# Expert results go back to the tokens by products with weighted 0/1 matrices, a block of eight for each group of places, inside the loop over the places

### What is the reference?

```python
g_sel = one_hot(argmax(h @ w_group_router), 4)          # one of 4 groups
top_v, top_i = top_k(h @ w_expert_router within it, 2)  # two of its 4 experts
w_all = softmax(top_v) * g_p at those two, else 0       # (tokens, 4, 4)
for gi in range(4):
    y = y + einsum('bsef,efd->bsd',
                   silu(h @ w_e1[gi]) * (h @ w_e3[gi]) * w_all[:, :, gi, :, None], w_e2[gi])
x = x + g2 * y
```

### What does the change do?

The places are put in groups: a wide place alone, two of 64 rows together, so that a group fills up to 128 partitions; there are ten groups. VectorE makes for each group a matrix (tokens x rows) that holds a token's weight at its row and zero elsewhere, TensorE turns it, ScalarE copies it, and eight products with the group's results, one for each 128 columns of the model width, give their part of the sum for all 384 tokens. VectorE adds each product into `xT`. The block of a group stands right behind the input products of the place two after the group's last; the block of the last group stands at the end of the layer. The stores of results, the indirect gathers, the scaling, the turning back and the work on the slots of the last two experts are taken out, and so is the zero fill of the HBM tensor of results. The order of the free places is slightly changed, so that places of 64 rows stand in pairs. The second part of a wide place's output product moves from bank 6 to bank 1.

```diff
-RANK_AT = (3, 4, 5, 6, 7, 0, 8, 1, 9, 2, 10, 11, 12)
+RANK_AT = (3, 4, 5, 6, 0, 7, 8, 1, 9, 10, 2, 11, 12)
...
+def _groups():
+    groups, i = [], 0
+    while i < NE:
+        n = 1 if wide(i) else 2
+        groups.append(tuple(range(i, i + n)))
+        i += n
+    return groups
+TAIL_BANKS = (0, 1, 2, 3, 4, 6, 7, 0)
+GROUPS = _groups()
+GROUP_OF = {i: (g, j) for g, some in enumerate(GROUPS) for j, i in enumerate(some)}
+GROUP_AT = {some[-1] + 2: g for g, some in enumerate(GROUPS[:-1])}
+def products_to(g):
+    return KD * (g + 1)
...
-        x_y = [scr[0:CAP, KD * CAP + i * D:KD * CAP + (i + 1) * D] for i in range(2)]
-        x_pair = scr[:, KD * CAP:KD * CAP + D]
+        x_y = [scr[:, KD * CAP + i * D:KD * CAP + (i + 1) * D] for i in range(2)]
+        x_pair = x_y[(len(GROUPS) - 1) % 2]
...
+                def turn_pick(g):
+                    rows_ = P if len(GROUPS[g]) == 2 else CAP
+                    pe.wait_ge(pick_ready.sem, pick_ready.at(l, g + 2))
+                    if g:
+                        pe.wait_ge(out_used.sem, out_used.at(l, KD + products_to(g - 1)))
+                    for t in range(NT):
+                        mm = pe.transpose(bank(7)[0:rows_, tok(t)], last_pick[:, t * P:t * P + rows_], ident)
+                    mm.then_inc(pick_turned.sem, 1)
+                def back_product(g, n, to):
+                    some = GROUPS[g]
+                    rows_ = P if len(some) == 2 else CAP
+                    if n == 0:
+                        pe.wait_ge(pickT_ready.sem, pickT_ready.at(l, g + 1))
+                        last = parts_to(NE - 1) + 2 if some[-1] == NE - 1 else parts_to(some[-1] + 1)
+                        pe.wait_ge(xy_ready.sem, xy_ready.at(l, last))
+                    if n >= 2 and some[-1] < NE - 1:
+                        pe.wait_ge(out_used.sem, out_used.at(l, KD * (g + 1) + n - 1))
+                    if n == KD - 1 and some[-1] == NE - 1:
+                        pe.wait_ge(out_used.sem, out_used.at(l, KD * (g + 1) + 1))
+                    pe.matmul(bank(to)[:, 0:T], x_y[g % 2][0:rows_, n * P:(n + 1) * P], last_pickT[0:rows_], start=True,
+                              stop=True, skip_group_check=True).then_inc(out_done.sem, 1)
...
+                    if e in GROUP_AT:
+                        for n in range(KD):
+                            back_product(GROUP_AT[e], n, 6 + n % 2)
...
-                    if e == 0:
-                        pe.wait_ge(pick_ready.sem, pick_ready.at(l, 2))
-                        for t in range(NT):
-                            mm = pe.transpose(bank(7)[:, tok(t)], last_pick[:, tok(t)], ident)
-                        mm.then_inc(rank_done.sem, 1)
+                    if e + 1 in GROUP_AT:
+                        turn_pick(GROUP_AT[e + 1])
...
-                def turn_back(n, t):
-                    pe.matmul(back_bank(n)[:, tok(t)], y_a[t][:, n * P:(n + 1) * P], ident, start=t == 0, stop=False,
-                              is_transpose=True, skip_group_check=True)
+                turn_pick(len(GROUPS) - 1)
                 project(NE - 1, 0)
-                for t in range(2):
-                    pe.wait_ge(mix_ready.sem, mix_ready.at(l, t + 1))
-                    for n in range(KD - 2):
-                        turn_back(n, t)
-                pe.wait_ge(mix_ready.sem, mix_ready.at(l, NT))
                 for n in range(KD):
-                    pe.wait_ge(xy_ready.sem, xy_ready.at(l, parts_to(NE - 1) + 1 + n // 4))
-                    for t in range(0 if n >= KD - 2 else 2, NT):
-                        turn_back(n, t)
-                    pe.matmul(back_bank(n)[:, 0:T], x_pair[:, n * P:(n + 1) * P], last_pickT, start=False, stop=True,
-                              skip_group_check=True).then_inc(out_done.sem, 1)
+                    back_product(len(GROUPS) - 1, n, TAIL_BANKS[n])
...
+                def copy_pick(g):
+                    rows_ = P if len(GROUPS[g]) == 2 else CAP
+                    ac.wait_ge(pick_turned.sem, pick_turned.at(l, g + 1))
+                    ac.activation(last_pickT[0:rows_], bank(7)[0:rows_, 0:T], ACT.Copy).then_inc(pickT_ready.sem, 1)
...
-                def store_rows(i):
-                    ac.wait_ge(xy_ready.sem, xy_ready.at(l, parts_to(i + 1)))
-                    rows_ = CAP if wide(i) else BIG
-                    ac.dma_start(ys_d[bass.ds(first_of.get(i, i) * CAP, rows_), :], x_y[i % 2][0:rows_])\
-                      .then_inc(y_stored[i % 2].sem, 16)
...
-                def scale_back(t):
-                    ac.wait_ge(back_in[t].sem, back_in[t].at(l, 32))
-                    ac.activation(y_a[t], y_a[t], ACT.Identity, scale=rt[:, 91 + t:92 + t]).then_inc(scaled_back.sem, 1)
-                scale_back(0)
-                scale_back(1)
...
+                step(ve.tensor_tensor(pairs, along(rank), down(cc("rank_at")), ALU.is_equal))
+                chain.settle()
+                for c, of in enumerate((rk, rw)):
+                    for t in range(NT):
+                        step(ve.tensor_tensor(place_room, pairs, along(of[:, t, FREE.start:FREE.stop]), ALU.mult))
                         chain.settle()
-                        step(ve.tensor_reduce(gden, sel[:, :, :], AX.X, ALU.add))
+                        step(ve.tensor_reduce(one_of[c][:, t, FREE.start:FREE.stop], place_room, AX.X, ALU.add))
...
+                def make_pick(g):
+                    if g:
+                        ve.wait_ge(pick_turned.sem, pick_turned.at(l, g))
+                    for j, i in enumerate(GROUPS[g]):
+                        width = CAP if wide(i) else BIG
+                        for t in range(NT):
+                            if i in FREE:
+                                place_, weight = (of[:, t, i:i + 1] for of in one_of)
+                            else:
+                                place_, weight = (of[:, t, i:i + 1] for of in (rk, rw))
+                            o = ve.tensor_scalar(last_pick[:, t * P + BIG * j:t * P + BIG * j + width], cc("iota", 0, width),
+                                                 place_, weight, ALU.is_equal, ALU.mult)
+                    o.then_inc(pick_ready.sem, 1)
+                def add_back(g, n, to):
+                    ve.wait_ge(out_done.sem, out_done.at(l, KD * (g + 1) + n + 1))
+                    for c, s in enumerate((CTX, LAT)):
+                        o = ve.scalar_tensor_tensor(xT[:, n, s], bank(to)[:, s], mod[:, 40 + n, c:c + 1],
+                                                    xT[:, n, s], ALU.mult, ALU.add)
+                        if c == 0:
+                            step(o)
+                    o.then_inc(out_used.sem, 1)
...
-                for e in range(NE - 1):
+                for e in range(NE):
                     open_hidden(e)
+                    if e in GROUP_AT:
+                        for n in range(KD):
+                            add_back(GROUP_AT[e], n, 6 + n % 2)
+                    if e + 1 in GROUP_AT:
+                        make_pick(GROUP_AT[e + 1])
                     if e >= 1:
                         keep_out(e - 1)
-                open_hidden(NE - 1)
-                keep_out(NE - 2)
+                make_pick(len(GROUPS) - 1)
...
-                for t in range(NT):
-                    ve.wait_ge(scaled_back.sem, scaled_back.at(l, t + 1))
-                    ve.scalar_tensor_tensor(y_a[t], y_b[t], rt[:, 94 + t:95 + t], y_a[t], ALU.mult, ALU.add)\
-                      .then_inc(mix_ready.sem, 1)
                 for n in range(KD):
-                    ve.wait_ge(out_done.sem, out_done.at(l, KD + n + 1))
-                    for c, s in enumerate((CTX, LAT)):
-                        o = ve.scalar_tensor_tensor(xT[:, n, s], back_bank(n)[:, s], mod[:, 40 + n, c:c + 1],
-                                                    xT[:, n, s], ALU.mult, ALU.add)
-                        if c == 0:
-                            step(o)
-                    o.then_inc(out_used.sem, 1)
-                ve.wait_ge(out_used.sem, out_used.at(l, 2 * KD))
+                    add_back(len(GROUPS) - 1, n, TAIL_BANKS[n])
...
-                gp.wait_ge(slot_ready.sem, slot_ready.at(l, 3))
-                for s in y_stored:
-                    gp.wait_ge(s.sem, s.at(l, s.per_layer))
-                for t in range(NT):
-                    for k, to in enumerate((y_a[t], y_b[t])):
-                        gp.indirect_dma_start(
-                            to, None, ys_d, bass.IndirectOffsetOnAxis(slot_back[:, k * NT + t:k * NT + t + 1], 0),
-                            bounds_check=NE * CAP - 1, oob_is_err=False).then_inc(back_in[t].sem, 16)
```

More of the change, by code:

```diff
@@ L227, in part_before, with wide_before @@
     return parts_to(j) + n + 1
+def _groups():
[11 more added lines that the diff above has]
+    return KD * (g + 1)
+def wide_before(i):
+    return max((j for j in range(i) if wide(j)), default=None)
 def rows_loaded(i):
@@ L317, in hybrid_step @@
```

(100 more changed lines are left out.)

### Where does the old version spend its time?

How to read it: one execution, slowest core, us unless ns; L and a number is a source line. 1 busy time by engine, 2 the same in 40 slices (tenths; PEclk the granted TensorE clock), 3 DMA queues, 4 the chain that set the end, 5 groups by cost and what they waited for, 6 DMA issues and landing times.

```text
span 1847.4 us, 24946 instructions
## 1 busy us (share of the span) xinstructions
PE 1742.3 (94%) x9874; PEld 1073.5 (58%) x9874; DVE 821.3 (44%) x1896; ACT 441.8 (24%) x954; POOL 118.8 (6%) x160
## 2 busy tenths in 40 slices
PE   6999999999999998999889999999999999799986
PEld 3445656588877683333335556666888877433332
DVE  1296464465543353111133965635655445411113
ACT  3311334343100121101043124433421112211102
POOL 0000201000000021000020021000000002100002
PEclk8999999999999998999989999999999999899998
DMA  9672192331466668999971312313313336899995
GB/s 403 228 280 93 54 399 97 114 138 72 174 261 228 260 280 342 421 420 424 426 281 73 144 55 94 141 61 114 114 69 118 109 138 251 343 421 422 423 425 213
DMA packets 57749, 421.34 MB, mean 228 GB/s; under 512 B 7088, under 2 KB 8256, under 8 KB 33568
## 3 DMA queue, kind: packets, MB, share of 16 engines
q1 hardware_dynamic: 40032, 369.36, 50.4%
q0 software_dynamic: 9632, 33.07, 4.9%
q10 hardware_dynamic: 7968, 17.31, 2.4%
HBM read 386.12 MB, written 31.49 MB: 226 GB/s over the span
## 4 chain that ended last, share of the span: by engine, by line
PE 80%; DMA 14%; DVE 3%; issue 1%; ACT 1%; SPq 0%; POOL 0%; DVEq 0%
PE psum L962 19%; PE psum L1239 19%; PE psum L1228 9%; DMA ring<-we_in 8%; PE psum L1415 7%; PE psum L965 7%; DMA ytok<-we_in 3%; PE psum L1447 3%; PE psum L882 2%; DMA ring<-wch_in 2%; PE psum L940 1%; PE psum L1422 1%; PE psum L1314 1%; PE psum L1193 1%; PE psum L1058 1%
## 5 line engine op out<-in xcount | busy, mean ns | idle before, releaser
L962 PE MATMUL psum<-hT,ring 128*128 128x384 f32 x1088 | 363.9, 489 | 0.1
L962 PEld LDWEIGHTS psum<-hT,ring 128*128 128x128 f32 x1088 | 202.9, 190 | 141.2 <-issue 12.4
L1228 PE MATMUL psum<-pc,ring 128*128 128x384 f32 x512 | 175.7, 486 | 0.0
L1239 PE MATMUL psum<-hT,ring 128*128 128x192 f32 x768 | 143.0, 329 | 1.8 <-ACT vals L1621 1.8
L2750 DVE TENSOR_TENSOR ytok<-pc,psum 128x256 f32<-128x256 f32 (+1 forms) x32 | 14.5, 455 | 286.9 <-ACT pc L1920 286.9
L1239 PEld LDWEIGHTS psum<-hT,ring 128*128 128x128 f32 x768 | 126.1, 190 | 18.6 <-issue 9.6
L2121 DVE SCALAR_TENSOR_TENSOR pc<-pc,par 128x384 f32<-128x384 f32 x240 | 127.2, 610 | 0.0
L965 PE MATMUL psum<-ring,hT 128*128 128x512 f32 x288 | 125.2, 593 | 0.0
L1228 PEld LDWEIGHTS psum<-pc,ring 128*128 128x128 f32 x512 | 94.4, 190 | 51.9
L1415 PE MATMUL psum<-ring,scr 128*64 128x512 f32 x384 | 91.9, 634 | 18.6 <-DMA ring<-we_in 14.4
L1617 ACT ACTIVATE pc<-psum 128x384 f32<-128x384 f32 x72 | 35.3, 491 | 292.2 <-PE psum L962 292.2
(11 more groups left out here) (449 smaller groups left out, 2561.3 us busy)
## 6 DMA issues: line engine op xcount, KB each, us to landing
ring<-we_in SPq DMA_DIRECT2D x32, 2048.0 KB, 28.0
pc<-we_in SPq DMA_DIRECT2D x28, 2048.0 KB, 26.9
ring<-wch_in SPq DMA_DIRECT2D x18, 2048.0 KB, 8.2
ring<-wgate_in SPq DMA_DIRECT2D x16, 2048.0 KB, 8.3
ring<-wmod_in SPq DMA_DIRECT2D x18, 1024.0 KB, 6.2
pc<-wmod_in SPq DMA_DIRECT2D x24, 768.0 KB, 7.7
ring<-wbr_in SPq DMA_DIRECT2D x16, 1024.0 KB, 4.9
late_room<-we_in SPq DMA_DIRECT2D x10, 1536.0 KB, 26.4
```

Source lines behind the costliest of these rows:

```text
L962: mm = pe.matmul(F[:, 0:T], wv[:, k, n * P:(n + 1) * P], hT[:, k, :], start=k == 0, stop=k == KD - 1)
L1228: mm = pe.matmul(bank(7)[:, 0:T], wv[:, c, (n % 4) * P:(n % 4 + 1) * P], pc[:, MERGE_SLOT[i], c, :], start=c == 0, stop=c == 3)
L1239: mm = pe.matmul(to, weights[:, k, :], tokens[:, k, :], start=opens and k == 0, stop=k == 3, skip_group_check=True)
```

### What were the times without the change?

| what | value |
|---|---|
| median of 3 runs | 1851.46 us (1849.49 to 1853.06) |
| the profiled execution, its own time | 1849.1 us |
| its span | 1847.4 us |
| granted TensorE clock, mean over the span | 0.978 |
| TensorE busy | 1742.3 us (94%) |
| VectorE busy | 821.3 us (44%) |
| ScalarE busy | 441.8 us (24%) |
| DMA moved | 421.34 MB |
| input products of a place of 64 rows (32 matmul instructions, L1415) | 7.09 us, 9.49 us for the last place |

### Did it help?

The kernel now needs 4.2% more time.

| | before | after |
|---|---|---|
| median | 1850.47 us (1849.3 to 1853.06, 4 runs) | 1928.53 us (1927.61 to 1929.69, 4 runs) |
| ratio | | 1.042, 95% interval 1.0402 to 1.0438 |
| span of the profiled execution | 1847.4 us | 1925.7 us |
| granted TensorE clock, mean | 0.978 | 0.985 |
| TensorE busy | 1742.3 us | 1839.4 us |

The changed kernel is 78 us slower. In its page (PE, PEclk and DMA are shares of 40 slices, as before; a slice is now 48 us) TensorE stands at 9 in the expert stages from 722 to 963 us and from 1637 to 1878 us, and the DMA row falls from 9 to 3 or 4 at 915 us and at 1829 us, long before the stages end: the weights are there early. L1456 is the input product, which was L1415; L1441 is the product that returns results.

The account below looks back on a forecast made before the run. The prediction held the expert stage bound by weight streaming, with TensorE almost level, so added blocks would make TensorE the limit: 1851.5 + 124 - 28 - 8 - 2 = 1937 us, taken as 1935, range 1908 to 1958 us.

Parts of the forecast that it names:

- TensorE can take in about 28 us before it alone bounds the stage: Expert stage: input products waited only 28.3 us for weights in both layers, so TensorE has room for about that much more.
- One block costs 6.9 us: Expert-stage block: 1.1 + 6 x 0.76 + 0.65, near 6.3 us, plus 0.6 us for three transposes; eighteen give 124 us.
- the pace of 0.76 us a chunk: Inside a block: VectorE's two-instruction addition takes 4.53 us for six chunks, and TensorE with two banks follows it.
- The weight waits come back, and 8 us of slowed input products: Expert stage: 28.3 us of weight waits return, and three or four slowed input products (9.49 against 7.09 us) go, 8 us.
- the second term: Input products slowed after weight waits: three or four of these go, giving back 8 us.
- One microsecond at the end of each layer: Layer end: gathered rows, scaling and twelve transposes leave the path, but the last pick is late; only 1 us per layer gained.
- The removed VectorE instructions give nothing: Before the loop: the removed small VectorE instructions run beside the first input products, so removing them gains nothing.
- The rival of the forecast: Expert stage: products fill TensorE gaps, store and gather bytes were the true limit, 1840 us; chance of over 0.2% faster 0.03.

### Why was the prediction right?

The forecast was 1935 us with a range of 1908 to 1958 us; the kernel took 1928.5 us, against 1850.5 us before.

**The main cause.** TensorE was already the second limit of the expert stages, close behind the weights, and the change puts 144 products of 128x384 into its stream there, 18 blocks of eight. Each product is followed by its addition on VectorE. With the blocks alone left out of the changed kernel it took 1825.1 us. With all products put in but no additions it took 1901.1 us. With both it is 1928.5 us. So the products cost 76 us net, the additions and the waiting for them 27 us, and the rest of the change (no stores, no gathers, a new end of the layer, a new order of the places) had brought 25 us (1850.5 to 1825.1). The sum is +78 us. The kernel before took 1852.6 us beside the two runs with parts left out, so the terms are good to about 2 us.

The 76 us are net because eight products alone hold TensorE for 5.36 us, 96 us in 18 blocks, while the kernel without blocks had waited 12.5 us for weights before its input products, and these waits go once the products are in.

**TensorE can take in about 28 us before it alone bounds the stage.** Right as to the waits. The input products had waited 28.3 us for weights in both layers; after the change no such wait is left in the profile.

**One block costs 6.9 us.** Right in size, by luck: two misses cancel. The block itself takes 6.71 us where 6.3 were forecast, and the turn of the matrix 0.33 us where 0.6 were: 7.04 us together. The step that failed is the pace of 0.76 us a chunk (the part of the sum for 128 columns of the model width), which took VectorE alone for the limit. With two banks a product waits for the addition of two chunks before it, and that addition for its own product, so two chunks take one trip around. The chain of the changed kernel shows one: 0.93 us of product, 0.75 us of addition and two hand-overs of about 0.04 us, 1.76 us, or 0.88 us a chunk. A product that starts on an idle TensorE takes these 0.93 us from start to end, against 0.65 us for each of a run of them, and all of it counts when the next use of the bank has to wait for it. VectorE was idle for part of each trip, as two additions take 1.5 us of the 1.76. This is read from the trace; no run used more than two banks. The Trainium skill, in "PSUM — Partial Sum Buffer", section "PSUM bank collisions raise a hardware error", says to guard PSUM with semaphores by bank and quadrant, or more simply by bank; here that guard is the wait of a product for the addition of two chunks before.

**The weight waits come back, and 8 us of slowed input products.** The waits came back, and the second term was too small. TensorE was given 18 x 7.04 = 127 us more, and the two stages grew by 44.2 + 39.2 = 83 us, so 43 us came back inside them; the forecast had 28 + 8 + 2. The input products of the 32 places took 243.0 us before and 231.9 us after, so 11 us came back where 8 were forecast. Of these, 10 us are in five places that had waited 2.3 to 5.4 us for weights and took 8.76 to 9.87 us in place of 7.09.

The forecast's comparison of 9.49 us after a wait for weights with 7.09 us without one misread the second: that place had also waited, 2.27 us. Three places of the kernel before, second layer (start us, us; in brackets the idle time before, and what ended it):

```profile
1724.50 8.78 PE L1415 MATMUL psum<-pc,scr 128*64 128x512 f32 x32 [2.27 <-DMA pc<-we_in]
1757.43 7.09 PE L1415 MATMUL psum<-ring,scr 128*64 128x512 f32 x32 [2.27 <-DMA ring<-we_in]
1806.32 9.49 PE L1415 MATMUL psum<-ring,scr 128*64 128x512 f32 x32 [5.42 <-DMA ring<-we_in]
```

The two longest waits, 5.42 and 4.84 us, were followed by the slowest input products (9.49 and 9.87 us). Of the waits near 2.3 us, some were followed by slowed input products and some were not.

**One microsecond at the end of each layer.** It gave about 1 us in the first layer and none in the second. From the end of the last input products to the last sum of squares TensorE took 23.8 us in the first layer and 22.3 us in the second before. After the change, counted from the end of the block, it is 22.7 and 22.5 us. The gathered rows and the transposes do go: in the second layer the way from the last output product to the last sum is 10.5 us instead of 13.1. But the last matrix comes 2.5 us late from VectorE, and the output product after that wait took 4.75 us instead of 3.67; the granted clock from 1901 to 1906 us was 0.75 there, and 1.00 over the same product before.

**Where the forecast's sum and the time part.** The sum gave 1937 us, +86; measured are +78. The blocks cost 3 us more than forecast, 5 us more came back in the stages than forecast, and the first expert stage began 5.7 us earlier, which the forecast did not have. So the closeness of the time is in part luck too.

**The removed VectorE instructions give nothing.** Nothing contradicts it, and it was not tried by itself.

**The rival of the forecast** was that the products would slide into gaps of TensorE, that the 7 MB of stores and gathers in each layer were the true limit, and that the time would end at 1840 us. It falls by size. Without blocks the removal of these transfers, with the new end of the layer, was worth 25 us, less than the 103 us of the blocks; and the products found no gaps to slide into, as putting them in without the additions took the kernel from 1825.1 to 1901.1 us. The additions on VectorE without the products cost 10 us (1835.1 against 1825.1). TensorE's waits for the matrices, which VectorE makes, rose with them from 2.5 to 6.8 us in each layer, 2.5 us of it at the end of the layer; VectorE as such had room.

**The order of the places.** The new order alone made the kernel before 7 us slower (1859.3 against 1852.1 us, ratio 1.0043), because the results of a wide place were then stored late and gathered late. The changed kernel stores and gathers nothing. So the 25 us above are net of whatever the order costs in it; the order was not tried separately in the changed kernel. It is not the loss: the kernel without blocks has the new order too, and took 1825.1 us.

**What stays open.** In the profiled execution of the changed kernel the first expert stage begins 5.7 us earlier, at 699.5 us against 705.2. In the five runs with parts of the blocks left out, none of which has the zero fill of the HBM tensor of results either, it begins at 703.4 to 704.1 us, and at 705.4 us in the kernel before with the new order. So some 1.5 us may go with the missing fill. The other 4 us are not explained by the change: up to that stage these five runs differ from the changed kernel in one constant at most, the limit for an overflowing place. The 4 us arise in the router just before the stage, where the granted clock was 0.67 over 15 us before (683 to 698 us), 0.89 after (681 to 696 us), and 0.66 to 0.69 in those five (682.2 to 697.2 us); no run tells why. The earlier start brought little: TensorE then waited 9.5 us for the rows of the next place in place of 3.4 us.

### What carries over to other kernels?

Moving work from the DMA queues to TensorE pays only up to TensorE's own waits in that stage; sum the waits that its products have there (28 us here) and set them against the added time (127 us here) before building it. By this trace, a block of product and addition over two banks runs at half a round trip a chunk, so where (product + addition + hand-overs) / 2 is more than either engine needs for a chunk, it is the pace: 0.88 us here, where TensorE alone needs 0.65 to 0.67 us and VectorE 0.75. When an ablation removes results that steer later branches, fix the branch first, or the run measures another program.

### What did the runs show of the hardware?

The short waits inside the blocks did not lower TensorE's clock, while long waits for weights went ahead of slowed products. In the kernel before, TensorE waited 5.42 us for weights up to 1806.3 us; the granted clock of the next 4.7 us was 0.50, the level of 1.2 GHz, and 0.98 in the 4.8 us after them, and the input products took 9.49 us. After a wait of 2.27 us they took 7.09 us at a granted clock of 1.00 in one place, and 8.78 us at 0.81 in another. Windows after the change, each over a block (us, busy time of PE, PEld, DVE, ACT, POOL, then the granted clock, DMA share and GB/s):

```profile
1812.00:1820.00 8.00, 7.44 (x26) 3.16 (x24) 5.88 (x17) 0.59 (x2) 0.00 (x0) 1.00 1.01 424
1833.00:1840.00 7.00, 6.44 (x21) 2.95 (x22) 5.54 (x17) 0.35 (x1) 0.00 (x0) 1.00 0.98 372
```

TensorE stood idle in three gaps of about 0.19 us in each, and the granted clock stayed at 1.00, the level of 2.4 GHz; it was 1.00 over each of the 18 blocks. The Trainium skill, in "TensorE: Matmul & The Clock Gate", section "A second HAM failure mode: psum-queue depth-cycling", tells of a kernel in which short idle times between groups of products, from cycling through PSUM banks, let the clock swing between its levels. This case's trace shows no such swing: the two banks are cycled with a gap each time, and the clock held.

The same weight transfers of 2 MB landed a median 28.0 us after their issue before the change and 12.8 us after it (into `ring`), with the same bytes each. It was 23.6 us without the blocks, where TensorE again waited for weights, and 14.3 us with all products and no additions, where it did not. So most of the long time before was not a transfer's own, but time behind others in the queue: at the 422 GB/s of the stage 2 MB move in 5 us, as an estimate.
